# Three rotating banks for the dense products, a third spare bank, and values groups beside the scores

**Profiler page.** One profiled execution on the slowest core, in us unless ns is written; L12 is line 12 of the kernel. 1 busy time (PEld: TensorE's weight loads), 2 busy tenths in 40 slices (PEclk: granted clock), 3 DMA queues, 4 the chain that ended last, 5 costly groups with the idle time before them and its releaser, 6 DMA issues.

```text
span 839.8 us, 10722 instructions
## 1 busy us (share of the span) xinstructions
PE 828.2 (99%) x4125; PEld 676.8 (81%) x4125; DVE 484.8 (58%) x683; ACT 432.1 (51%) x621; POOL 58.0 (7%) x105
## 2 busy tenths in 40 slices
PE   8999999999999999999999999999999999999996
PEld 5887877788888888888888878777888888888885
DVE  7654566475776555455567546564776755455535
ACT  4676767554455434443448676755444543443331
POOL 0022230000000000000000414100000000000000
PEclk9999999999999999999999999999999999999998
DMA  8854443566449566646337542446664576656501
GB/s 290 264 199 138 137 139 126 176 211 217 148 151 316 186 201 201 191 160 201 101 110 252 185 141 91 156 139 210 226 198 150 199 258 197 200 156 200 196 0 51
DMA packets 93498, 148.31 MB, mean 177 GB/s; under 512 B 3460, under 2 KB 54916, under 8 KB 93448
## 3 DMA queue, kind: packets, MB, share of 16 engines
q1 hardware_dynamic: 93448, 147.62, 53.7%
HBM read 146.56 MB, written 1.05 MB: 176 GB/s over the span
## 4 chain that ended last, share of the span: by engine, by line
PE 92%; DVE 3%; ACT 2%; issue 1%; DMA 1%; SPq 0%; POOL 0%; POOLq 0%; ACTq 0%; DVEq 0%
PE bank L1338 83%; PE bank L1353 2%; PE bank L1319 2%; PE bank L1444 1%; DVE w_lo L1061 1%; PE bank L1395 1%; PE bank L1434 1%; ACT shared L983 1%; PE bank L1363 1%; DMA tables<-in_tables 1%; PE bank L1422 1%; DVE shared L1119 1%; ACT w_hi L925 0%; ACT shared L999 0%; DVE x L1179 0%
## 5 line engine op out<-in xcount | busy, mean ns | idle before, releaser
L1061 DVE TENSOR_TENSOR w_lo<-raw,w_hi 128x2048 fp32r<-128x2048 f32 (+5 forms) x178 | 313.0, 1763 | 114.8 <-ACT w_hi L925 114.6
L1338 PE MATMUL bank<-w_hi,act_hi 128*128 128x512 f32 (+2 forms) x848 | 333.7, 394 | 0.7 <-DVE w_lo L1061 0.5
L1338 PE MATMUL bank<-w_hi,act_lo 128*128 128x512 f32 (+2 forms) x848 | 324.3, 382 | 0.0
L1338 PE MATMUL bank<-w_lo,act_hi 128*128 128x512 f32 (+2 forms) x848 | 324.0, 382 | 0.0
L925 ACT CAST w_hi<-raw 128x2048 fp32r<-128x2048 f32 (+3 forms) x140 | 253.6, 1812 | 95.5 <-PE bank L1338 77.1
L1338 PEld LDWEIGHTS bank<-w_hi,act_hi 128*128 128x128 f32 x848 | 159.3, 188 | 32.8 <-issue 3.8
L1338 PEld LDWEIGHTS bank<-w_hi,act_lo 128*128 128x128 f32 x848 | 159.3, 188 | 30.7
L1338 PEld LDWEIGHTS bank<-w_lo,act_hi 128*128 128x128 f32 x848 | 159.6, 188 | 27.3 <-issue 0.2
L1338 PE MATMUL bank<-w_hi,y_hi 128*128 128x512 f32 x240 | 94.9, 395 | 0.0
L1338 PE MATMUL bank<-w_hi,y_lo 128*128 128x512 f32 x240 | 93.5, 390 | 0.0
L1338 PE MATMUL bank<-w_lo,y_hi 128*128 128x512 f32 x240 | 93.5, 390 | 0.0
(11 more groups left out here) (127 smaller groups left out, 557.4 us busy)
## 6 DMA issues: line engine op xcount, KB each, us to landing
raw<-in_w_in SPq DMA_DIRECT2D x42, 1024.0 KB, 5.2
raw<-in_w_gate SPq DMA_DIRECT2D x44, 512.0 KB, 3.9
raw<-in_w_up SPq DMA_DIRECT2D x44, 512.0 KB, 4.9
raw<-in_w_down SPq DMA_DIRECT2D x22, 1024.0 KB, 4.9
raw<-in_w_o SPq DMA_DIRECT2D x8, 1024.0 KB, 5.3
raw<-in_w_in SPq DMA_DIRECT2D x8, 768.0 KB, 4.4
raw<-in_w_pa SPq DMA_DIRECT2D x4, 768.0 KB, 4.4
raw<-in_w_pc SPq DMA_DIRECT2D x4, 768.0 KB, 4.4
```

The lines of the kernel that those rows point to most:

```text
L1061: dve.tensor_tensor(weights(w_lo, i, HI_SLOTS)[:, cols], weights(raw, i, RAW_SLOTS)[:, cols], weights(w_hi, i, HI_SLOTS)[:, cols].bitcast( ...
L1338: ins = pe.matmul(bank[use[0]][:, 0:width], a, w[:, k, c0:c0 + width], start=start and k == 0 and p == 0, stop=stop and k == nk - 1 and p ...
```

**Old kernel.**

- time, median of 3 runs: 840.64 us (840.58 to 840.89)
- the profiled execution's own time: 841.62 us
- its span: 839.8 us
- TensorE busy: 828.2 us (99%)
- VectorE busy: 484.8 us (58%)
- ScalarE busy: 432.1 us (51%)
- GpSimd busy: 58.0 us (7%)
- mean DMA rate: 177 GB/s
- longest wait of a dense product (L1338) in the whole span: 0.5 us, for a low part of VectorE

**Reference program.**

```python
def _mixer(x, w_in, b_f, w_pa, w_pb, w_pc, w_o):
    hcat = jnp.einsum('bsd,de->bse', x, w_in)
    qa, ka, va, fa, qb, kb, vb, qc, kc, vc, g = jnp.split(hcat, offsets, axis=-1)
    ya = _fox_attention(...)       # 6 heads, causal, with a cumulated forget gate
    yb = _dilated_attention(...)   # 4 heads of keys, 3 query groups with dilations 1, 4, 16
    yc = _moba_attention(...)      # 6 heads; at this length plain causal attention
    gates = jax.nn.sigmoid(g.astype(jnp.float32)).reshape(bsz, s, N_BRANCH, D_MODEL)
    merged = (gates[:, :, 0] * jnp.einsum('bse,ed->bsd', _merge_heads(ya), w_pa)
              + gates[:, :, 1] * jnp.einsum('bse,ed->bsd', _merge_heads(yb), w_pb)
              + gates[:, :, 2] * jnp.einsum('bse,ed->bsd', _merge_heads(yc), w_pc))
    return jnp.einsum('bsd,de->bse', merged, w_o)
# per layer: x = LN(a * x + _mixer(x)); x = LN(a * x + (silu(x @ w_gate) * (x @ w_up)) @ w_down)
```

**Patch.** Dense products from chunk 3 of the queries, keys and values on, and those of gates and projections, take banks 0, 1 and 2 in rotation. Bank 3 joins the spare banks 6 and 7 from chunk 3 to the end of the projections. The third dilation's scores go into two spare banks, in the tick of the other two. A values group goes into the next tick, behind the turning of the next unit's probabilities and ahead of the scores; only the last pair of the first branch keeps its half tick.

```diff
--- before.py
+++ after.py
@@ -141,9 +141,17 @@
     def bank(b):
         return b, count.next(("bank", b))
 
+    aux_banks = [[6, 7]]
+    dense = [0]
+
     def aux_bank():
         aux[0] += 1
-        return bank(6 + aux[0] % 2)
+        return bank(aux_banks[0][aux[0] % len(aux_banks[0])])
+
+    def dense_bank():
+
+        dense[0] += 1
+        return bank(dense[0] % 3)
 
     def turn(src, buf, k0, nk, t, dst, dst_k0, ready):
 
@@ -305,8 +313,10 @@
             if 0 <= k - 2 < len(units):
                 d = stage_of[k - 2]
                 d["pt"] = aux_bank()
+                d["values_of"] = stage_of[k - 3] if d["t"] == 0 and k >= 3 else None
                 d["last"] = k - 2 == len(units) - 1
                 plan.append(("turn_p", d))
+            value_products(k - 3)
             if k < len(units):
                 b, p, t = units[k]
                 u = layer * len(units) + k
@@ -318,21 +328,24 @@
                                    sum_n=count.next("sum") if b == 1 else 0, s2=None)
                 stage_of[k]["qk"] = qk_last[b]
                 plan.append(("scores", stage_of[k], g0 + b, layer))
+                if b == 1 and t:
+                    stage_of[k]["s2"] = [aux_bank(), aux_bank()]
+                    plan.append(("scores2", stage_of[k], g0 + 1))
 
         def half_tick():
             k = tick_at[0] - 1
             if 0 <= k - 1 < len(units) and stage_of[k - 1]["b"] == 1:
                 weigh(stage_of[k - 1])
-            if 0 <= k < len(units) and stage_of[k]["b"] == 1 and stage_of[k]["t"]:
-                stage_of[k]["s2"] = [bank(4), bank(5)]
-                plan.append(("scores2", stage_of[k], g0 + 1))
-            if 0 <= k - 2 < len(units) and stage_of[k - 2]["t"] == TT - 1:
-                d = stage_of[k - 2]
+            if k - 2 == PAIRS[0] * TT - 1:
+                value_products(k - 2)
+
+        def value_products(k):
+            if 0 <= k < len(units) and stage_of[k]["t"] == TT - 1 and "o" not in stage_of[k]:
+                d = stage_of[k]
                 d["o"] = aux_bank()
                 plan.append(("values", d, g0 + d["b"], count.next("values")))
                 for t in range(TT):
                     y_turned[d["b"], t] = d["o"]
-
         qk_last = {}
         y_turned = {}
         later = []
@@ -340,11 +353,11 @@
 
         def attend(ticks):
 
-            attending[0] = ticks and (mid[0] or tick_at[0] < len(units) + 2)
+            attending[0] = ticks and (mid[0] or tick_at[0] < len(units) + 3)
             if ticks and mid[0]:
                 half_tick()
                 mid[0] = False
-            elif ticks and tick_at[0] < len(units) + 2:
+            elif ticks and tick_at[0] < len(units) + 3:
                 tick()
                 mid[0] = True
             finish_lo()
@@ -446,7 +459,9 @@
                 if t == 0:
                     second_norm(4, 0)
         for c in range(2, len(QKV)):
-            use = [bank(2 * (c % 2) + t) for t in range(TT)]
+            if c == 3:
+                aux_banks[0] = [6, 7, 3]
+            use = [dense_bank() if c > 2 else bank(t) for t in range(TT)]
             for half in range(2):
                 for t in range(TT):
                     if (c, half, t) in ((2, 1, TT - 1), (3, 1, 0)):
@@ -463,7 +478,7 @@
 
         def gates(b):
             for n in range(2):
-                use = [bank(2 * n + t) for t in range(TT)]
+                use = [dense_bank() for t in range(TT)]
                 for half in range(2):
                     for t in range(TT):
                         mm(at[("gate", b, n, half)], t, ("act", ACT_SLOTS[half]), [(use[t], 0, NW, half == 0, half == 1)],
@@ -479,7 +494,7 @@
         def proj(b):
             for n in range(2):
                 for t in range(TT):
-                    use = bank(2 * n + t)
+                    use = dense_bank()
                     if (b, n, t) == (2, 1, 0):
                         turn_merged(0, 0)
                     mm(at[("proj", b, n)], t, ("y", Y_SLOTS[b]), [(use, 0, NW, True, True)],
@@ -496,6 +511,7 @@
             proj(b)
 
 
+        aux_banks[0] = [6, 7]
         wo_use = {}
         for t in range(TT):
             wo_use[t] = [bank(2 * n + t) for n in range(2)]
@@ -986,6 +1002,9 @@
                     u = step[1]
                     b, n = u["pt"]
                     act.wait_ge(filled[b], n)
+                    if u["values_of"] is not None:
+                        vb, vn = u["values_of"]["o"]
+                        act.wait_ge(filled[vb], vn)
                     t = u["t"]
                     act.copy(prob_t[:, t:2 * t + 1, :], group_view(bank[b], t + 1, 2 * P)).then_inc(drained[b], 1)
                 elif kind == "weigh":
@@ -1131,7 +1150,7 @@
                         slot = 2 * (u["u"] % 4) + e
                         pr = prob[u["t"]][e]
                         nm = neg_max[:, slot:slot + 1]
-                        dve.wait_ge(drained[b], n - 1)
+                        dve.wait_ge(drained[u["s"][e][0]], u["s"][e][1])
                         dve.wait_ge(filled[b], n)
                         dve.tensor_tensor_reduce(group_view(pr, GROUPS, w)[:, 2, :], bank[b][:, 0:w],
                                                  dil_mask[:, 2, :], -SCALE, nm, ALU.add, ALU.min,
```

**Estimate beforehand.** The prediction took TensorE to bound the kernel, busy 99% of the span. From 840.6 us it subtracted a 2.5 us gain and added a 1.0 us cost: 839.1 us, with 836.5 to 841.6 holding 8 times in 10.

**After the run.** Change in run time: +0.33%.

The changed kernel takes 843.35 us (median of 6 runs, 842.94 to 845.2) against 840.76 us of the kernel before beside it: 2.6 us or 0.33% slower, ratio 1.0033, 95% interval 1.002 to 1.0046. A part of that offset lies ahead of the attention: the 31st matmul of a dense product starts at 30.22 us in before and at 29.61 in after, and from there to the last one after is 1.9 us longer.

The account below looks back on a forecast made before the run.

Parts of the forecast that it names:

- TensorE's stream bounds the kernel, and fewer breaks shorten it: Whole kernel: TensorE busy 99% of the span, so only breaks in its stream can be gained, about 0.1 us per change.
- moved values: Values groups between dense products: fourteen of sixteen move beside other small groups, saving about 1.4 us.
- joined scores: Four late dilated score groups: each loses its 0.11 us restart and mostly one change of matmul kind, saving about 0.8 us.
- earlier dilated scores bring the probabilities forward: Dilated stage: probabilities come half a tick earlier, saving perhaps 0.3 us of short waits.
- chunk 3 waits about 0.7 us for bank 1 in the first layer: First layer, start of chunk 3: TensorE waits about 0.7 us until ScalarE has copied chunk 2's second tile out of bank 1.
- tighter banks cost 0.3 us elsewhere: Mainly projections and entry to the output product: banks return sooner, behind VectorE's long splits, costing 0.3 us more.
- The way to the other side: Rotating banks: three too few, a dozen waits of 0.3 us, together 3.5 us, about 842.6 us; slower by over 0.2%: 0.15.

**Why the prediction was wrong.**

The prediction was 839.1 us, 1.5 us faster; measured were 843.35 us, 2.6 us slower than before, outside its range of 836.5 to 841.6.

**Main cause.** The slowdown is new waits of TensorE at three kinds of places, 5.0 us of idle time in the trace and about 6.2 us from start to start of its matmuls, which outweigh a gain of 3.2 us. The largest is a matter of order on another engine: joining the third dilation's scores to the other two puts their exponentials ahead of the weighing of the unit before in ScalarE's queue, and TensorE waits 3.0 us in all for that weighing (1.29 and 0.20 us in each of the two layers). With the weighing alone moved back in front the kernel took 840.42 us, 2.9 us less than the changed kernel; with the two bank collisions alone removed it took 840.91, 2.4 us less; with both 837.7, which is 3.2 us faster than the kernel before.

**That TensorE's stream bounds the kernel, and fewer breaks shorten it:** right, and sized too low. The prediction put the breaks at 2.2 us (1.4 for moved values, 0.8 for joined scores); with the weighing moved and the bank collisions removed 3.2 us were left. It counted one change of matmul kind saved per moved group, 0.1 us, times 14. The traces give 0.20 us for a group of the commonest form, since the slow start of the next dense product goes as well (0.34 us to its second matmul instead of 0.23), and 12 moved groups and not 14, since the last pair of each layer finds nothing to stand beside. As for such changes, the Trainium skill, TensorEngine Tiling (Array Packing), Key Properties, says that a change of tiling mode drains TensorE; the trace agrees that a change costs time, 0.21 us from the 64-row scores to the 64-column values where 0.12 is the pace.

**That earlier dilated scores bring the probabilities forward, worth 0.3 us:** this is the step that failed, and in sign. The prediction, as it put it, had them "forward by half a tick" and looked only at when the scores exist. The exponentials did come forward, from 106.62 to 104.25, but at the cost of the unit before. They need the reductions of all three dilations, which VectorE, behind a 1.73 us split, has ready for the first head just ahead of 104.25, where the exponentials start. ScalarE idles 2.83 us for them at the head of its queue, and the weighing, placed behind, slips from 106.02 in the kernel before to 108.37. With the weighing put back in front the time fell by 2.9 us: that is the cost, where a gain of 0.3 was forecast. The Trainium skill, PSUM — Partial Sum Buffer, Engine vs sequencer instructions, says that the queues of ScalarE, VectorE and GpSimd are strictly first in, first out; the trace agrees: the reciprocal that the weighing needs was there at 107.46 (107.31 plus 0.15), and the weighing still started only when the weight cast ahead of it was over, near 108.4. The reciprocal itself was late by the same queue: VectorE's split ahead of it waited 0.94 us for ScalarE's cast of the queries, which stood behind the exponentials.

**That chunk 3 waits about 0.7 us for bank 1 in the first layer:** right; 0.62 us in the trace of the changed kernel, about 0.8 from start to start. That the size fits so well is in part luck, as it changes from one execution to the next with a weight piece from memory that ScalarE casts ahead of the copy: ScalarE had waited 0.40 us for the piece in this trace, 1.24 us in the run with the weighing moved, where TensorE then waited 0.85, and 2.14 us in the run with the third dilation's scores back in the half tick, where it waited 1.70. Neither edit moves anything ahead of this place.

**That tighter banks cost 0.3 us elsewhere:** too low, a second term that was mis-sized. It named the place (the entry to the output product) and the holder (VectorE behind a long split), but it looked at the rotating dense banks, and the list of waits shows no loss at any other return of theirs. The loss came from the spare banks: in the second layer the return from three to two handed the turning of the merged rows the bank of the turning before it, and TensorE waited 1.37 us (1.56 from start to start). The edit that removes this wait and the one at chunk 3 took 2.4 us off.

**The way to the other side, 842.6 us by a dozen waits of 0.3 us at the returns of the rotating banks:** near the measured time by luck; the traces show no such wait at the returns of the dense banks, beyond the one at chunk 3.

**What to carry to other kernels.**

When one plan orders the work of several in-order engines, moving a step earlier for one engine moves it earlier in every queue: before joining groups, follow the queue of each engine that consumes them, and see what now stands behind an instruction whose input is late. Change the number of buffers in a rotation only with the assignment written out at the seams, on entry and on return, in each pass; a remainder that falls well in one layer can fall on the busiest bank in the next. Breaks in a saturated TensorE stream are worth removing (12 fewer, with the joined scores, gave 3.2 us here), but one ill-ordered wait of 1.3 us, 1.5 from start to start, takes back five or six of them.

**What had not been expected of the hardware.**

A dense product behind a small group starts slowly beyond its first step: 0.34 us from its first matmul to the second behind scores or values and 0.315 behind transposes (512 wide, in the kernel before), and then, as means over the 512-wide products of the kernel before, 0.233 us at the second and third step, 0.230 at the fifth to seventh and 0.227 from about the eleventh on. Why the pace takes ten matmuls to settle was not tried.
